# Output projection by token halves, with the next FFN's first norm inside its second half

### What is the reference?

```python
merged = sigmoid(merge_a + b_merge[0]) * p_a + sigmoid(merge_r + b_merge[1]) * p_r
x = x + g2 * (merged @ w_out)                         # w_out is 1024 x 1024

h = rmsnorm(x, norm_ffn2) * (1.0 + sc3) + sh3         # mean over all 1024 channels of a token
x = x + 0.5 * g3 * ((silu(h @ w1) * (h @ w3)) @ w2)   # d_ff is 2816
```

### Which lines change?

The projection moves out of `pe_merge` and `dve_merge` into functions of its own. Its 32 steps now go through all 8 chunks for quarters 0 and 1, and then through all 8 chunks for quarters 2 and 3. ScalarE and VectorE square and add quarters 0 and 1 as the steps of the first half finish. The two f32 sum matmuls stand behind steps 17 and 18, in PSUM banks 6 and 7. From step 19 on VectorE makes one `dve_normed` after each residual, and ScalarE modulates. The last three `dve_normed` come after step 31. The last FFN starts without its own first-half norm; its first two matmul groups wait for the residuals that free banks 0 and 1.

```diff
+    def early(n, g):
+        return n == 2 and g < 2
     def fst(n, g, c):
-        return FSTM if late(n, g) else FTM[c % 2]
+        return FSTM if late(n, g) else FTM[g % 2] if early(n, g) else FTM[c % 2]
     def sum_bank(n, g):
-        return (7, 5)[g % 2] if late(n, g) else 6
+        return (7, 5)[g % 2] if late(n, g) else 6 + g if early(n, g) else 6
...
+                elif n and m == 0:
+                    pe.wait_ge(RES.sem, RES.at((1, NCH - 1, 2)))
...
+                if n and tg == 0 and m == 0:
+                    pe.wait_ge(RES.sem, RES.at((1, NCH - 1, 3)))
...
-            act.wait_ge(WOM.sem, WOM.at((NCH - 1, 3)))
...
-        for d in range(NCH):
-            if dl == 0:
-                pe.wait_ge(WOL[j].sem, WOL[j].at(j))
-            for tq in range(4):
...
-                    i = d * 4 + tq - 2
-                    pe.wait_ge(RES.sem, RES.at((1, i // 4, i % 4)))
+    OUT_STEPS = [(d, 2 * th + tl) for th in range(2) for d in range(NCH) for tl in range(2)]
+
+    def pe_out(pe):
+        for s, (d, tq) in enumerate(OUT_STEPS):
+            j, dl = d // 2, d % 2
+            if s == 0:
+                pe.wait_ge(MMG.sem, MMG.at((NCH - 1, 2)))
+            if s == 16:
+                pe.wait_ge(MMG.sem, MMG.at((NCH - 1, 3)))
+            if s >= 2:
+                pe.wait_ge(RES.sem, RES.at((1,) + OUT_STEPS[s - 2]))
+            if dl == 0 and s < 16:
+                pe.wait_ge(WOL[j].sem, WOL[j].at(j))
+            for k in range(NCH):
+                mm = pe.matmul(ps(s % 2), lhsT=WO[j][:, k, dl * 128:(dl + 1) * 128], rhs=MG[k][:, tok(tq)],
+                               start=(k == 0), stop=(k == NCH - 1))
+            mm.then_inc(WOM.sem, WOM.up((d, tq)))
+            if s in (17, 18):
+                pe_square_sum(pe, 2, s - 17)
+
+    def act_out(act):
+        for d, g in OUT_STEPS[:16]:
+            act_square(act, 2, g, d)
+        for g in range(2):
+            act_rs(act, 2, g)
+        act.wait_ge(MODS.sem, MODS.at(('na', 2)))
+        for g in range(2):
+            for c in range(NCH):
+                act_modulate(act, 2, g, c)
+
+    def dve_out(dve):
+        dve.wait_ge(MODS.sem, MODS.at(('hg', 1)))
+        for s, (d, tq) in enumerate(OUT_STEPS):
+            dve.wait_ge(WOM.sem, WOM.at((d, tq)))
+            dve.scalar_tensor_tensor(out=XT[:, d, tok(tq)], in0=ps(s % 2), scalar=HG[:, 8 + d:9 + d],
+                                     in1=XT[:, d, tok(tq)], op0=ALU.mult, op1=ALU.add).then_inc(
+                RES.sem, RES.up((1, d, tq)))
+            if 3 <= s <= 16:
+                dve_square_add(dve, 2, *OUT_STEPS[s - 1][::-1])
+            if s >= 19:
+                dve_normed(dve, 2, (s - 19) // NCH, (s - 19) % NCH)
+        for c in range(5, NCH):
+            dve_normed(dve, 2, 1, c)
```

More of the change, by code:

```diff
@@ L412, in act_square @@
                     act.wait_ge(FAD.sem, FAD.at((n, pg, pc)))
+            elif early(n, g):
+                if c >= 2:
+                    act.wait_ge(FAD.sem, FAD.at((n, g, c - 1)))
             elif c >= 3:
@@ L432, in pe_square_sum @@
             pe.wait_ge(NLN.sem, NLN.at(((0, 3), 0)))
-        elif g % 2 and not late(n, g):
+        elif g % 2 and not late(n, g) and not early(n, g):
             pe.wait_ge(NLN.sem, NLN.at(((n, g - 1), 0)))
@@ L518, in pe_ffn @@
             pe.wait_ge(CON.sem, CON.at('all'))
-        for g in range(2):
-            pe_square_sum(pe, n, g)
-        if n == 0:
+            for g in range(2):
+                pe_square_sum(pe, n, g)
             pe_ada(pe, 0)
@@ L575, in act_ffn @@
             act.wait_ge(EPC.sem, EPC.at('set'))
-        else:
-            act.wait_ge(WOM.sem, WOM.at((NCH - 1, 3)))
[L579 to L587, removed]
+            for g in range(2):
+                for c in range(NCH):
+                    act_square(act, n, g, c)
+            for g in range(2):
+                act_rs(act, n, g)
+            act.wait_ge(MODS.sem, MODS.at(('na', n)))
+            for g in range(2):
+                for c in range(NCH):
+                    act_modulate(act, n, g, c)
         for tg in range(2):
@@ L622, in dve_ffn @@
     def dve_ffn(dve, n):
-        for g in range(2):
-            for c in range(NCH):
-                if n == 0:
+        if n == 0:
+            for g in range(2):
+                for c in range(NCH):
                     dve_ada_term(dve, g, c)
-                if c:
-                    dve_square_add(dve, n, g, c)
-        if n == 0:
+                    if c:
+                        dve_square_add(dve, n, g, c)
             dve_mod(dve, 0)
             dve_mod(dve, 1)
-        for g in range(2):
-            for c in range(NCH):
-                dve_normed(dve, n, g, c)
+            for g in range(2):
+                for c in range(NCH):
+                    dve_normed(dve, n, g, c)
         for tg in range(2):
@@ L1404, in pe_merge @@
                 mm.then_inc(MGD.sem, MGD.up((d, tq)))
-        pe.wait_ge(MMG.sem, MMG.at((NCH - 1, 1)))
-        for d in range(NCH):
+    OUT_STEPS = [(d, 2 * th + tl) for th in range(2) for d in range(NCH) for tl in range(2)]
+    def pe_out(pe):
+        for s, (d, tq) in enumerate(OUT_STEPS):
             j, dl = d // 2, d % 2
-            if dl == 0:
-                pe.wait_ge(WOL[j].sem, WOL[j].at(j))
-            for tq in range(4):
-                if d == 0 and tq < 2:
-                    pe.wait_ge(MMG.sem, MMG.at((NCH - 1, 2 + tq)))
-                else:
-                    i = d * 4 + tq - 2
-                    pe.wait_ge(RES.sem, RES.at((1, i // 4, i % 4)))
[L1416 to L1419, removed]
+            if s == 0:
[5 more added lines that the diff above has]
+            if dl == 0 and s < 16:
+                pe.wait_ge(WOL[j].sem, WOL[j].at(j))
+            for k in range(NCH):
[4 more added lines that the diff above has]
+                pe_square_sum(pe, 2, s - 17)
@@ L1450, in dve_merge @@
                     MMG.sem, MMG.up((d, tq)))
[L1451 to L1457, removed]
     def sp_out(sp):
@@ L1481, in _ @@
             pe_merge(pe)
+            pe_out(pe)
             pe_ffn(pe, 2)
@@ L1498, in _ @@
             act_merge(act)
+            act_out(act)
             act_ffn(act, 2)
@@ L1515, in _ @@
             dve_merge(dve)
+            dve_out(dve)
             dve_ffn(dve, 2)
```

### Where does the old version spend its time?

One profiled execution on the slowest core, in us unless ns is written; L12 is line 12 of the kernel. 1 busy time (PEld: TensorE's weight loads), 2 busy tenths in 40 slices (PEclk: granted clock), 3 DMA queues, 4 the chain that ended last, 5 costly groups with the idle time before them and its releaser, 6 DMA issues.

```text
span 1884.0 us, 27280 instructions; the slowest of 8 cores (1880.0 to 1884.0 us)
## 1 busy us (share of the span) xinstructions
PE 1694.8 (90%) x9796; PEld 853.6 (45%) x9796; DVE 753.2 (40%) x1204; ACT 690.7 (37%) x1044; POOL 223.1 (12%) x300
## 2 busy tenths in 40 slices
PE   0699999999985799798998976999969999999999
PEld 0344444444431365445553764444423444444444
DVE  3544344343363523463346357433453222222111
ACT  1422112221434489856993245222124221121100
POOL 0000110001104200031003117000000010100100
PEclk9999999999998799999998977999988999999999
DMA  9877858778250100003001212322122362834623
GB/s 254 218 146 148 170 120 177 146 145 157 38 103 1 23 13 2 1 1 63 2 2 18 34 18 37 60 34 34 23 45 45 68 105 48 165 74 86 110 64 88
DMA packets 53587, 145.30 MB, mean 77 GB/s; under 512 B 11856, under 2 KB 14672, under 8 KB 53456
## 3 DMA queue, kind: packets, MB, share of 16 engines
q0 software_dynamic: 32960, 83.96, 28.7%
q1 hardware_dynamic: 19344, 55.40, 9.1%
q10 hardware_dynamic: 1152, 4.19, 0.9%
HBM read 214.90 MB, written 8.39 MB: 119 GB/s over the span
## 4 chain that ended last, share of the span: by engine, by line
PE 75%; ACT 8%; DVE 5%; issue 4%; POOL 3%; SPq 3%; DMA 1%; ACTq 0%; DVEq 0%; POOLq 0%
PE pp L540 16%; PE pp L544 16%; PE pp L567 15%; ACT arena L1079 5%; PE pp L981 5%; PE pp L1042 4%; PE pp L1398 3%; PE pp L1402 3%; PE pp L1417 3%; PE pp L1025 2%; PE pp L824 2%; SPq L276 2%; PE pp L1390 2%; PE pp L1394 2%; POOL arena L1288 1%
## 5 line engine op out<-in xcount | busy, mean ns | idle before, releaser
L540 PE MATMUL pp<-arena 128*128 128x512 bf16 x1408 | 339.5, 382 | 12.5 <-ACT arena L477 9.4
L544 PE MATMUL pp<-arena 128*128 128x512 bf16 x1408 | 335.9, 382 | 0.0
L567 PE MATMUL pp<-arena 128*128 128x512 bf16 x1408 | 305.4, 379 | 0.0
L643 DVE TENSOR_TENSOR arena<-arena,pp 128x512 bf16<-128x512 f32 x176 | 120.8, 687 | 409.9 <-PE pp L544 399.0
L596 ACT ACTIVATE arena<-pp 128x512 f32<-128x512 f32 x176 | 104.8, 597 | 463.3 <-PE pp L540 463.3
L1079 ACT ACTIVATE arena<-pp 128x1024 bf16<-128x1024 f32 x256 | 239.1, 1044 | 11.9 <-PE pp L1025 11.6
L540 PEld LDWEIGHTS pp<-arena 128*128 128x128 bf16 x1408 | 137.9, 98 | 186.6 <-issue 25.7
L544 PEld LDWEIGHTS pp<-arena 128*128 128x128 bf16 x1408 | 138.5, 98 | 167.9 <-issue 3.9
L567 PEld LDWEIGHTS pp<-arena 128*128 128x128 bf16 x1408 | 137.7, 98 | 167.7 <-issue 3.4
L1042 PE MATMUL pp<-arena 128*128 128x129 bf16 x2048 | 164.5, 221 | 9.3 <-ACT arena L1079 6.9
L1042 PEld LDWEIGHTS pp<-arena 128*128 128x128 bf16 x2048 | 116.9, 98 | 71.5 <-issue 69.3
(11 more groups left out here) (148 smaller groups left out, 1595.9 us busy)
## 6 DMA issues: line engine op xcount, KB each, us to landing
arena<-w_ada SPq DMA_DIRECT2D x72, 512.0 KB, 9.5
arena<-f1w POOLq DMA_DIRECT2D x44, 512.0 KB, 11.3
arena<-f2w POOLq DMA_DIRECT2D x44, 512.0 KB, 7.7
outT<-arena SPq DMA_DIRECT2D x16, 512.0 KB, 4.6
arena<-f1w POOLq DMA_DIRECT2D x16, 384.0 KB, 14.0
arena<-f2w POOLq DMA_DIRECT2D x16, 384.0 KB, 11.2
arena<-f1w POOLq DMA_DIRECT2D x16, 320.0 KB, 16.9
arena<-w_in POOLq DMA_DIRECT2D x10, 512.0 KB, 5.9
```

What stands on the lines that cost most here:

```text
L540: mm = pe.matmul(ps(2 * q), lhsT=W1s[sl][:, k, fl * 128:(fl + 1) * 128], rhs=HTG[:, k, half * 512:(half + 1) * 512], start=(k == 0), stop= ...
L544: mm = pe.matmul(ps(2 * q + 1), lhsT=W3s[sl][:, k, fl * 128:(fl + 1) * 128], rhs=HTG[:, k, half * 512:(half + 1) * 512], start=(k == 0), s ...
L567: mm = pe.matmul(ps(4 + half), lhsT=W2s[j % 2][:, f, dl * 128:(dl + 1) * 128], rhs=GT[:, f, half * 512:(half + 1) * 512], start=(f == 0), ...
L643: dve.tensor_tensor(out=GT[:, f, half * 512:(half + 1) * 512], in0=SL[q], in1=ps(2 * q + 1), op=ALU.mult).then_inc(GLU.sem, GLU.up((n, tg, ...
```

### How long did it take before?

| what | before |
| --- | --- |
| time, median of 3 runs | 1885.6 us |
| time of the profiled execution | 1885.62 us |
| its span on the slowest core | 1884.0 us |
| spans of the 8 cores | 1880.0 to 1884.0 us |
| PE busy | 1694.8 us (90%) |
| DVE busy | 753.2 us (40%) |
| ACT busy | 690.7 us (37%) |
| granted clock of PE, mean of the slowest core | 0.962 |

### Faster or slower?

Change in run time: -1.3%.

| what | before | after |
| --- | --- | --- |
| time, median of 4 runs | 1884.73 us | 1859.74 us |
| ratio to before, 95% interval | | 0.9866 (0.9846 to 0.9885) |
| time of the profiled execution | 1885.62 us | 1859.63 us |
| its span on the slowest core | 1884.0 us | 1858.1 us |
| granted clock of PE, mean of the slowest core | 0.962 | 0.968 |

The account below looks back on a forecast made before the run. TensorE was taken to bound the projection and FFN, but not the stretch between, held by the serial norm and half clock. Gain 26.9 - 2.6 + 0.8, about 25 us, gave 1861 us, range 1856 to 1867.

Parts of the forecast that it names:

- The gap: Between the last projection matmul and the FFN's third group: 34.6 us before, about 7.7 us after, 26.9 us less.
- the work left behind the last projection matmul: After the projection: one residual and four multiplies, each handed to ScalarE, about 4.9 us, under the first two FFN groups.
- The share of the clock: Between projection and third FFN group: TensorE's half clock (0.51), with the serial norm, makes up 27.7 us; no separate size.
- the two f32 sums inside the projection: Inside the projection: two sums of two 0.59 us passes each, with weight loads about 2.6 us more.
- a wait that goes: At the projection's second step: its 0.79 us wait goes, since that step now reads quarter 1.
- The way to a slower kernel: Projection steps: VectorE's two operations hold up PSUM banks, TensorE falls to half clock; about 1916 us; over 2% slower: chance 0.02.
- The sum: From the projection to the third FFN group: 26.9 - 2.6 + 0.8, about 25 us gained.

### Why was the prediction right?

The cause of the gain is that the last FFN's first-half norm no longer stands alone between the output projection and the FFN. From the last residual of the projection to the FFN's third matmul group, the first that runs at the pipeline's pace, it was 34.50 us and is 7.58 us, 26.92 us less; the projection itself took 0.77 us more. With the projection's new order alone, and the whole norm still behind it, no gain was measured.

- The gap. The prediction put the third group 7.7 us behind the projection, 26.9 us earlier than before, because one residual and four multiplies would fit under the FFN's first two groups, and only the Silu table load and the product would show. The traces give 26.92 us, and the steps are those forecast: the work left behind the last projection matmul, put at 4.9 us, ended 4.8 us after it (1395.74 to 1400.51), and the third group started 7.7 us after it. TensorE still waits 0.2 us for the last modulation and 0.7 us for the first product.
- The share of the clock. The prediction named the half clock, beside the serial norm, as a part of the 27.7 us of the gap that are not needed matmuls, without a price for it. With needless matmuls on TensorE in the gap of the kernel before, the clock stayed at 1.00, and the gap shrank by only 0.97 us, from 34.50 to 33.53 us. ScalarE and VectorE set the pace: from the first modulation to the third group it took 16.70 us at the lower clock and 16.69 us at 1.00. Only the second f32 sum was on the path, where it took 2.05 us and then 1.10 us.
- The two parts of the norm. With the multiplies and modulations alone put behind the projection again, the kernel took 1870.6 us: 15.3 us less than the kernel before by the ratio (0.9919), and 10 us more than with the full change (0.9866), 10.58 us by the traces. So hiding squares, sums and roots gave about 15 us, and hiding the multiplies and modulations 10 to 11 us.
- The order. With the projection by token halves but the whole norm behind it, the kernel took 0.9992 (0.9979 to 1.0005) of the time before. The order makes early norm work possible; by itself it gains nothing that was measured. One part of the change was not run alone: the two sums now have PSUM banks of their own. In the kernel before the second sum's squares were added up at 1407.94, but it started at 1409.22, when the first sum's bank was free; by these two times banks of their own could give at most 1.3 us there, an estimate.
- What the change costs. The prediction took 2.6 us for the two f32 sums inside the projection, less 0.8 us for a wait that goes, or 1.8 us. The projection grew by 0.77 us. These are the terms that were mis-sized, the sums above all: each sum delays the next projection step by 0.86 us (1369.68 to 1370.54), 1.72 us for both, and the removed wait was 0.95 us (the second step began 2.68 us after the first in place of 1.73). For each sum the prediction had added two reported durations of 0.59 us, and something for weight loads; but in the trace the sum's two records together take 1.02 us, the next step starts 0.16 us before they end, and the weight loads run beside matmuls. By the Trainium skill, "FP8 and Floating Point Precision", section "TensorE Precision Notes", true f32 takes 4 passes through the array. The trace agrees: 0.86 us is four times 0.216 us, the pace of a bf16 matmul of the same shape here (1.73 us for eight).
- The way to a slower kernel, VectorE holding up the PSUM banks, did not occur. VectorE's wait ahead of a residual fell from 0.98 to 0.38 us in the last steps, so the steps kept 1.73 us and the clock 1.00. A third VectorE operation of 0.69 us to a step would not fit into these 0.38 us, by estimate.

The sum was 25 us; the medians give 25.0 us, but the traces give 26.15 us between the projection's start and the third group (26.92 - 1.72 + 0.95). That the sum meets the medians so closely is partly luck, since the cost of the sums was put 0.9 us too high. Spans of cores differ by up to 5.8 us within the profiled execution of the changed kernel, and the two profiles are of different cores, so the last microsecond isn't explained.

### What carries over to other kernels?

A norm between two matmul stages needs all channels of a token, so reorder the earlier stage so that a block of tokens is complete early, and run its norm beside the other block's matmuls; first add up the duration of what each engine must then do in one matmul step. Price what stays behind the last matmul operation by operation, with handoffs and table loads, against the matmuls that can run meanwhile. A low clock during a gap is a symptom until a run with the clock held up shows what it is worth.

### What did the runs show of the hardware?

- A clock drop can cost far less than it looks. In the kernel before the granted clock averaged 0.50 to 0.75 in the three stretches that make up the gap of 34.5 us between the projection and the FFN's third group, and holding it at 1.00 saved 0.97 us.
- The granted clock averaged 0.80 over 9.5 us, between its levels of 2.4 and 1.2 GHz, in the kernel whose multiplies stood behind the projection. TensorE had 11 matmuls in the stretch (4.08 us busy), the first after 2.51 us of silence. Eight FFN matmuls behind them took 3.42 us, where the third group's first eight took 1.89 us in the same kernel; meanwhile the modulations ran on, to 1411.21.
- The table load for Silu took 1.28 us behind the last modulation in the four traces read here. The Trainium skill, "ScalarE: Activation LUTs", section "What ACT_TABLE_LOAD costs", gives about 1283 ns for the load, and the trace agrees; it adds a drain of about 1380 ns for every switch, which these traces don't show. In the changed kernel the modulation ends at 1400.51, the load runs from 1400.53, and Silu starts at 1401.82.
